# Routing, experts and the last sums of a mixture-of-experts layer in one stage

### What is the reference?

```python
logits = h @ router_w + router_b
top_v, top_e = top_k(logits, 4)
gates = softmax(top_v)
# each token through each of its four experts e:
u = h @ w1[e] + b1[e]                                  # 1024 -> 2048
glu, lin = min(u[::2], 7), clip(u[1::2], -7, 7)
act = glu * sigmoid(1.702 * glu) * (lin + 1)
y = sum over the choices of gate * (act @ w2[e] + b2[e])   # 1024 -> 1024
out = layernorm(h * 2 ** 0.25 + y, ln2_g, ln2_b)
```

### What does the change do?

`route`, `experts` and `combine` become one stage. The last sums' buffers lie in memory of the experts (`ew_raw`, `ew_hi`, `ew_lo`, `ex_hi`, `ex_lo`, `act_hi`, `act_lo`). The norm's gain and shift, the bias and the layer's input are loaded after the last weights, and the gates' matrix is made and transposed among the last down units. The product for the further lists moves from GpSimd to VectorE and covers, for tile c, passes 1 to c only. It follows the first weight split, and the list itself follows the first expert's activation. The counters of passes are read later. Fillers (`busy`) are added and removed in places.

```diff
-            pool.wait_ge(s_b, 2)
-            pool.tensor_tensor(m.at_more[:], oh_flat.unsqueeze(2).broadcast_to([128, NK, 3 * (PASSES - 1), NE]),
-                               bc(val.rearrange("p i q f -> p i (q f)"), NE), ALU.mult).then_inc(s_b, 1)
...
+class Combine:
...
+        wide = [part[:, 2 * i:2 * i + 2, :].rearrange("p s (k d) -> p (s k) d", d=D).bitcast(F32) for part in (m.w_hi, m.w_lo) for i in range(2)]
+        few = [part[:].rearrange("p k q -> p (k q)").bitcast(F32) for part in (m.x_hi, m.x_lo, m.act_hi, m.act_lo)]
+        self.rows = [lambda k: few[k]] + [lambda k, w=w: w[:, k, :] for w in wide]
...
+    def load_fixed(self, sp):
+
+        sp.dma_start(self.lng, self.t["ln2_g"][0].partition_broadcast(128)).then_inc(self.s_gain, 16)
+        sp.dma_start(self.lnb, self.t["ln2_b"][0].partition_broadcast(128)).then_inc(self.s_gain, 16)
+        sp.dma_start(self.b2, self.t["moe_b2"][0]).then_inc(self.s_b2, 16)
+
+    def load_x1(self, sp, c):
+        a, R = self.tiles[c]
+        sp.dma_start(self.x1[0:R, c, :], self.x1d[a:a + R]).then_inc(self.s_x1[c], 16)
+
+    def load_rows(self, sp):
+
+        for c, (a, R) in enumerate(self.tiles):
+            src = self.ybuf[TOPK * a:TOPK * (a + R)].rearrange("(q k) d -> q k d", k=TOPK)
+            if c == 0:
+                for k in range(TOPK):
+                    sp.dma_start(self.few[k][0:R], src[:, k, :]).then_inc(self.s_rows[c], 16)
+            else:
+                sp.dma_start(self.wide[c - 1][0:R], src).then_inc(self.s_rows[c], 16)
+
...
+    def turn_gates(self, pe):
+        pe.wait_ge(self.s_gg, 2)
+        for c, (a, R) in enumerate(TILES):
+            last = pe.transpose(self.m.bank[0:NE, 6 + c // 4, (c % 4) * 128:(c % 4) * 128 + R], self.G[0:R, c, :], self.m.ident[0:R, 0:R])
+        last.then_inc(self.s_gt, 1)
+
+    def sums(self, pe, yfree):
+        bank, GT = self.m.bank, self.m.GT
+        pe.wait_ge(self.s_gt, 2)
+        pe.wait_ge(self.s_b2, 16)
+
+        def shift(c):
+            a, R = self.tiles[c]
+            for h in range(2):
+                pe.matmul(bank[0:R, 2 * (c % 4) + h, :], GT[:, a:a + R], self.b2[:, h * 512:(h + 1) * 512], start=True, stop=False)
+        for c in range(2):
+            shift(c)
+        busy(pe, self.m, 7, 80)
+        for c, (a, R) in enumerate(self.tiles):
+            if c == 2:
+                yfree(pe)
+            if c >= 4:
+                pe.wait_ge(self.s_r, c - 3)
+            if c >= 2:
+                shift(c)
+            pe.wait_ge(self.s_pk, 2 * c + 2)
+            self.landed(pe, c)
+            for k in range(2):
+                for h in range(2):
+                    last = pe.matmul(bank[0:R, 2 * (c % 4) + h, :], self.pick[0:R, c, k, 0:R], self.rows[c](2 + k)[0:R, h * 512:(h + 1) * 512],
+                                     start=False, stop=(k == 1))
+            last.then_inc(self.s_mm, 1)
+
...
+            x = x1[0:R, c, :]
+            dve.wait_ge(self.s_x1[c], 16)
+            self.landed(dve, c)
+            dve.wait_ge(self.s_mm, c + 1)
+            link(dve.scalar_tensor_tensor(x.rearrange("p (h n) -> p h n", h=2), x.rearrange("p (h n) -> p h n", h=2), ALPHA,
+                                          self.m.bank[0:R, 2 * (c % 4):2 * (c % 4) + 2, :], ALU.mult, ALU.add))
+            link(dve.scalar_tensor_tensor(x, self.rows[c](0)[0:R], self.gates[0:R, self.TURN[c], 0:1], x, ALU.mult, ALU.add))
+            dve.scalar_tensor_tensor(x, self.rows[c](1)[0:R], self.gates[0:R, self.TURN[c], 1:2], x, ALU.mult, ALU.add).then_inc(self.s_r, 1)
...
+def more_items(m, c):
+
+    first = TOPK * (c * (c - 1) // 2)
+    return m.at_more[:, first:first + TOPK * c].rearrange("p (k q) f e -> p k q f e", q=c)
+
+
+def experts(nc, m, t, o, x1d, s_w, s_g, s_go):
+
...
+            sp.dma_start(b1_raw, t["moe_b1"][0].rearrange("e (q n) -> (e q) n", n=512)).then_inc(s_b1, 16)
+            for k in range(RAW):
+                sp.dma_start(tile_memory(m, k, False), up_tile(t, 0, k)).then_inc(s_w[k], 16)
+            sp.wait_ge(s_b1l, 1)
+            for part, src in enumerate((b1h, b1l)):
+                sp.dma_start(b1d[part].rearrange("e (q n) -> (e q) n", n=512), src).then_inc(s_b1s, 16)
+            sp.wait_ge(s_b1s, 32)
             bias_rows(sp, 0)
...
+            sp.wait_ge(s_lo, tail * 12 + 8)
+            last_stage.load_fixed(sp)
+            for c in range(NT):
+                if c % 2 == 0:
+                    sp.wait_ge(s_lo, tail * 12 + 9 + c // 2)
+                last_stage.load_x1(sp, c)
+            sp.wait_ge(s_st, tail * 16 + 16)
+            last_stage.load_rows(sp)
+            last_stage.store(sp)
...
-            pool.wait_ge(s_ix, 2)
+            pool.wait_ge(s_ix, 4)
+            pool.wait_ge(s_cnt, 1)
+            tail = pool.value_load(counts[0:1, 2:3], min_val=NE - 1, max_val=ITEMS - 1)
...
+            last.then_inc(s_t, 1)
+            busy(pe, m, 4, 40)
             rows_T(1)
             pe.wait_ge(s_pick, 1)
+            pe.wait_ge(s_free, 1)
             up_bias(1)
...
-                if k == 6:
-                    for i in range(NT * TOPK):
-                        R = TILES[i // TOPK][1]
-                        last = pe.matmul(m.bank[:, 4, 0:384], m.at_rank[0:R, i, :], m.at_more[0:R, i].rearrange("p f e -> p (f e)"),
-                                         start=(i == 0), stop=(i == NT * TOPK - 1))
-                    last.then_inc(s_more, 1)
             rows_T(2)
-            busy(pe, m, 5, 20)
+            pe.wait_ge(s_more_in, 1)
+            for c in range(NT - 1, 0, -1):
+                R = TILES[c][1]
+                for k in range(TOPK):
+                    last = pe.matmul(m.bank[:, 5, 0:96 * c], m.at_rank[0:R, TOPK * c + k, :],
+                                     more_items(m, c)[0:R, k].rearrange("p q f e -> p (q f e)"),
+                                     start=(c == NT - 1 and k == 0), stop=(c == 1 and k == TOPK - 1))
+            last.then_inc(s_more, 1)
             activated_T(1)
-            pe.wait_ge(s_ix, 2)
+            pe.wait_ge(s_ix, 4)
+            pe.wait_ge(s_cnt, 1)
+            tail = pe.value_load(counts[0:1, 2:3], min_val=NE - 1, max_val=ITEMS - 1)
...
                 down_unit(8 + h, h)
+                if h == 2:
+                    last_stage.turn_gates(pe)
+
+            def yfree(eng):
+                eng.wait_ge(s_ye, tail * 2 + 4)
+            last_stage.sums(pe, yfree)
 
...
+            dve.tensor_tensor(m.at_item[:], oh_flat.unsqueeze(2).broadcast_to([128, NK, 3, NE]), bc(fields, NE), ALU.mult).then_inc(s_items, 1)
...
+            for i in range(0, NK, 5):
+                dve.tensor_tensor(m.at_rank[:, i:i + 5, :], bmid(iota, 5), bc(rank[:, i:i + 5], 128), ALU.is_equal).then_inc(s_a, 1)
+            dve.wait_ge(s_b1h, 1)
+            dve.tensor_tensor(b1l, b1_raw, b1h, ALU.subtract).then_inc(s_b1l, 1)
+            dve.wait_ge(s_t, 1)
+            slot_indices(dve, link, s_ix, m, [m.bank[:, 3, 32 * f:32 * f + 32].unsqueeze(1) for f in range(3)], 0, NE, lg.rearrange("p c e -> p (c e)"))
+            dve.wait_ge(s_ct, 1)
+            made(dve.memset(cm[:, 1:2], 1.0))
+            dve.tensor_reduce(cm[:, 0:1], m.bank[:, 2, 0:32], AX.X, ALU.max).then_inc(s_free, 1)
+            dve.wait_ge(s_free, 1)
+            low(0, 1)
...
+            dve.tensor_copy(counts, cm).then_inc(s_cnt, 1)
+            link(dve.tensor_tensor(val, fields.unsqueeze(2).broadcast_to([128, NK, PASSES - 1, 3]), bc(at_pass, 3), ALU.mult))
+            for c in range(1, NT):
+                made(dve.tensor_tensor(more_items(m, c).rearrange("p k q f e -> p k (q f) e"),
+                                       oh[:, c].unsqueeze(2).broadcast_to([128, TOPK, 3 * c, NE]),
+                                       bc(val[:, TOPK * c:TOPK * c + TOPK, 0:c].rearrange("p k q f -> p k (q f)"), NE), ALU.mult))
+            rows_low(1)
+            for p in range(1, 11):
                 low(p, p + 1)
-                if p == 3:
-                    rows_low(1)
-                if p == 9:
-                    dve.wait_ge(s_more, 1)
-                    found = m.bank[:, 4, 0:384].rearrange("p (q f e) -> p q f e", f=3, e=NE)
-                    slot_indices(dve, linker(dve, s_ixs), s_ix, m, [found[:, :, f, :] for f in range(3)], NE, ITEMS - NE, m.route[:, 0:384])
+                if p == 4:
+                    dve.wait_ge(s_ee, 1)
+                    link(dve.tensor_reduce(gs, gates, AX.X, ALU.add))
+                    link(dve.reciprocal(gs, gs))
+                    link(dve.tensor_tensor(gates, gates, bc(gs, TOPK), ALU.mult))
+                if p in (3, 6):
+                    i, j = (4, 12) if p == 3 else (12, 20)
+                    made(dve.tensor_tensor(m.at_rank[:, i:j, :], bmid(iota, j - i), bc(within[:, i:j], 128), ALU.is_equal))
+            seen()
+            dve.sem_inc(s_more_in, 1)
             dve.wait_ge(s_use, 8)
             clip()
             product(1)
             rows_low(2)
             activated_low(1)
```

(245 more changed lines are left out.)

105 lines of the change are left out of this document (5 added, 100 removed).

### What did one profiled run look like?

How to read it: one execution, slowest core, us unless ns; L and a number is a source line. 1 busy time by engine, 2 the same in 40 slices (tenths; PEclk the granted TensorE clock), 3 DMA queues, 4 the chain that set the end, 5 groups by cost and what they waited for, 6 DMA issues and landing times. The chain is left out here.

```text
span 2590.3 us, 36336 instructions
## 1 busy us (share of the span) xinstructions
PE 2317.7 (89%) x13736; PEld 2017.4 (78%) x13736; DVE 1788.2 (69%) x1625; ACT 1357.9 (52%) x1287; POOL 320.8 (12%) x195
## 2 busy tenths in 40 slices
PE   7988898698889898698968999999999999999975
PEld 7978787698767797698846888888888888888861
DVE  2246456569563454536467999999999999999966
ACT  2235454363342462133215777777777777777741
POOL 0001002035000000100230111111111111111110
PEclk9989998899987998798978999999999999999996
DMA  3312227661444634174236999999999999999955
GB/s 119 106 50 89 74 87 197 212 185 34 143 140 123 184 102 141 57 253 136 70 134 252 368 387 398 389 388 389 381 389 394 392 385 387 388 386 388 399 196 216
DMA packets 290092, 615.66 MB, mean 238 GB/s; under 512 B 23172, under 2 KB 183472, under 8 KB 256476
## 3 DMA queue, kind: packets, MB, share of 16 engines
q1 hardware_dynamic: 259276, 554.74, 58.8%
q0 software_dynamic: 9504, 34.61, 3.4%
q10 hardware_dynamic: 21216, 24.95, 2.8%
HBM read 550.25 MB, written 66.45 MB: 238 GB/s over the span
## 5 line engine op out<-in xcount | busy, mean ns | idle before, releaser
L2663 DVE TENSOR_TENSOR ew_lo<-ew_raw,ew_hi 128x2048 fp32r<-128x2048 f32 x384 | 870.4, 2286 | 90.2 <-ACT ew_hi L2716 87.1
L2716 ACT CAST ew_hi<-ew_raw 128x2048 fp32r<-128x2048 f32 x384 | 732.6, 1916 | 254.7 <-PE bank L2606 202.3
L411 PE MATMUL bank<-x_hi,p_hi 128*128 128x256 f32 (+1 forms) x1184 | 367.9, 311 | 86.2 <-DVE p_lo L389 61.9
L411 PE MATMUL bank<-x_lo,p_hi 128*128 128x256 f32 (+1 forms) x1184 | 354.2, 299 | 0.0
L411 PE MATMUL bank<-x_hi,p_lo 128*128 128x256 f32 (+1 forms) x1184 | 352.7, 298 | 0.0
L411 PEld LDWEIGHTS bank<-x_hi,p_hi 128*128 128x128 f32 x1184 | 245.4, 207 | 106.7 <-issue 75.3
L2606 PE MATMUL bank<-ew_hi,ex_hi 128*128 128x512 f32 x1024 | 278.6, 394 | 5.9 <-DVE ex_lo L2668 5.9
L2606 PE MATMUL bank<-ew_hi,ex_lo 128*128 128x512 f32 x1024 | 274.9, 390 | 0.0
L2606 PE MATMUL bank<-ew_lo,ex_hi 128*128 128x512 f32 x1024 | 274.0, 389 | 0.0
L411 PEld LDWEIGHTS bank<-x_lo,p_hi 128*128 128x128 f32 x1184 | 245.2, 207 | 2.1 <-issue 2.1
L411 PEld LDWEIGHTS bank<-x_hi,p_lo 128*128 128x128 f32 x1184 | 243.6, 206 | 0.0
(11 more groups left out here) (535 smaller groups left out, 3809.4 us busy)
## 6 DMA issues: line engine op xcount, KB each, us to landing
ew_raw<-in_moe_w SPq DMA_DIRECT2D x384, 1024.0 KB, 8.3
p_raw<-in_w_in SPq DMA_DIRECT2D x74, 512.0 KB, 4.0
columns<-p_out ACTq DMA_DIRECT2D x74, 260.0 KB, 2.1
pa_w_raw<-in_w_in SPq DMA_DIRECT2D x10, 1024.0 KB, 5.1
combine_arena<-choice_out SPq DMA_DIRECT2D x4, 2048.0 KB, 18.7
mg_gate<-columns SPq DMA_DIRECT2D x24, 260.0 KB, 4.5
cs_kv<-in_cache_kv_w SPq DMA_DIRECT2D x3, 2048.0 KB, 10.7
rows<-p_rows ACTq DMA_DIRECT2D x20, 256.0 KB
```

The costliest lines, as they stand in the source:

```text
L411: last = pe.matmul(out[:, 0:b - a], w[:, i % 3, k, :], x[:, k, a:b], start=(k == 0 and j == 0), stop=(k == KT - 1 and j == 2))
L2663: dve.tensor_tensor(m.w_lo[:, p % RING, :], m.raw[:, p % RAW, :], m.w_hi[:, p % RING, :].bitcast(F32), ALU.subtract).then_inc(s_lo, 1)
L2716: act.copy(m.w_hi[:, p % RING, :], m.raw[:, p % RAW, :]).then_inc(s_hi, 1)
```

### What were the times without the change?

| what | value |
|---|---|
| three runs, us | 2598.64, 2583.37, 2591.08; median 2591.08 |
| the profiled execution, us | 2592.18, its span 2590.3 |
| mean granted clock of TensorE | 0.933 |
| busy share of the span | PE 89%, PEld 78%, DVE 69%, ACT 52%, POOL 12% |
| L2663 DVE, the low part of a weight tile, x384 | mean 2286 ns |
| L2716 ACT, the high part of a weight tile, x384 | mean 1916 ns |
| 1327 to 1361 us (routing): busy us | PE 12.38, DVE 31.68, ACT 3.70, POOL 14.79; clock 0.60 |
| 1411 to 2513 us (expert loop): busy us | PE 1098.43, DVE 1013.59, ACT 826.28; clock 1.00 |
| 2526 to 2540 us: busy us | PE 11.77, DVE 1.56; clock 0.50 |
| 2550 to 2590 us: busy us | PE 16.38, DVE 34.35; clock 0.74 |

### Faster or slower?

Faster: a run takes 0.71% less time than it did.

| kernel | median us | runs | range us |
|---|---|---|---|
| before | 2593.5 | 7 | 2583.37 to 2603.11 |
| changed | 2575.3 | 7 | 2572.59 to 2579.85 |

The ratio is 0.9929, 95% interval 0.9912 to 0.9946: faster by 18 us, where 21.5 us were forecast. The profiled execution of the changed kernel took 2574.22 us, its span is 2572.1.

The account below looks back on a forecast made before the run. Where the change acts, chains of dependent work with idle engines between them bound the kernel, not throughput. The loop 17 us earlier plus 4.5 us at the end made 21.5 us: 2569 us, range 2557 to 2580.

Parts of the forecast that it names:

- the four operations: VectorE in routing: one-element operations after the slot lists took 14.48 us, while the wide product ran on GpSimd.
- The first expert product: End of routing: with the product on VectorE, a shorter list chain and one weight split first, about 1355, 18.5 us sooner.
- 2 us of waiting for the gather and the fillers: Ahead of the first expert product: 2 us allowed for the gather and 40 fillers.
- The warm clock of the first unit: First expert: its first unit finds a warm clock and 20 list products leave; together about 5 us more gain.
- The later lists: Before the loop: second lists follow the first activation, TensorE waits, 20 fillers are gone; about 6.5 us back.
- The fillers at the end: Ahead of the last sums: 80 fillers take 18.5 us, so the first tile's sums end near 2539.5, hardly earlier.
- The second tile: Last sums, tile 1: with the clock full it no longer waits 3.69 us; 4.5 us saved.
- The rival that the clock falls at the end: After the last product: shifts and fillers take 45 us, each tile's sums 7; about 2597 us, no chance of its own.

### Why was the prediction right, and where it was off?

The direction and the range were right: 2575.3 us were measured, 2569 forecast, between 2557 and 2580.

- **Main cause.** The largest part of the gain comes from taking the wide product for the further lists off GpSimd. In the kernel before it was the last long work of routing: 7680 elements per partition, 13.12 us, until 1359.80. Beside it one operation of VectorE on a single element per partition took 13.9 us and ended with it; its like took 0.16 us. With that product alone moved to VectorE and halved, in the three old stages, the four operations took 0.74 us, the first expert product came 9.1 us sooner, and the kernel took 2584.36 us, ratio 0.9951 (0.9935 to 0.9967); by the trace that is 10.6 of the change's 19.7 us between the start of routing and the last vector operation. In these 10.6 us are also the shorter list sums on TensorE, 1.92 us for 3.52.
- **VectorE's standstill alone isn't what it cost.** The prediction told the loss by VectorE's four operations. But the old stage ended for all engines together, and GpSimd's product ended only 0.7 us before VectorE's last operation of routing (1360.48). So even an unhindered VectorE would have let the next stage begin hardly sooner; this is argued from the times, as no run has the one without the other. The Trainium skill says in "SBUF — State Buffer", section "Who interferes with whom", that a VectorE instruction with two inputs in SBUF contends with a GpSimd instruction that reads SBUF, and that the contention is an exclusive lock. The trace agrees in who waited and until when: the held operation reads two SBUF columns, and it ended within 0.1 us of the product. It doesn't show how the wait began, as the held operation is recorded from 1345.94 and the product from 1346.68.
- **The first expert product was forecast 18.5 us sooner and came 19.1 us sooner,** or 19.9 counted from the start of routing. 9.1 of them are the product. 4.5 are the row split behind one weight split instead of four, by a kernel with both in the old stages. 4.1 are the shorter way to the first list of slots (13.6 us from TensorE's first filler of routing to the list's end, 17.8 before). No run separates the rest, 2.2 us, which holds the stage boundary. The prediction added up VectorE's work from the list on and 2 us of waiting for the gather and the fillers. VectorE did wait, 2.26 us; so in the changed kernel its product runs in the shadow of the fillers and doesn't delay the first expert product.
- **The warm clock of the first unit missed.** The prediction counted on TensorE's first expert unit at full clock, for 5 us together with the list products that leave the first expert. In the changed kernel's trace the first two groups of four products took 2.07 and 1.74 us, about as cold (near half clock) as before (2.08 and 1.91), at a granted clock of 0.62. From the first expert product to the end of the first expert's eight units passed 23.6 us instead of 27.7, so the term is 4 us, and 3.52 of it are the list products; that it came near 5 without the warm clock is luck. In the kernel without fillers at the end, whose code is the same up to there, one execution had the first products at 1.19 and 1.08 us and a clock of 1.00, and the eight units took 22.1 us. So the term of 5 us can hold, and whether it does changes from one execution to another; what decides it isn't shown. The idle time between the fillers and the first product doesn't: from the fillers' end to that product passed 3.8 us in that execution and 3.2 in the changed kernel's. The loop's first products were cold too (2.08 us, 1.20 before), which was not in the sum.
- **The later lists gave 6 us back, as forecast (6.5).** From the end of the eight units to the first bias of the loop passed 13.3 us, 7.1 before. That bias waited for VectorE's indices behind the first activation, and TensorE was idle for 5.50 us just ahead of it. With the indices made ahead of that activation, the idle time was 1.86 us and the loop began 3.8 us sooner; a difference that the trace shows and that the measured times (ratio 0.9936 against 0.9929) don't resolve. The other part of the 6 us wasn't tested.
- **The fillers at the end were read rightly, and sized a little low.** The prediction had the 80 fillers (products without use) ahead of the last sums eat up what earlier rows gain: they were put at 18.5 us and took 19.69. So the first sum came 27.0 us after the last product, 26.8 before, though the rows were requested 7 us sooner after that product than before. The second tile gained 3.6 us, not 4.5. Without the fillers the kernel took 2570.44 us and the second tile began 10.5 us sooner, with the clock at 0.50 in the first tile's sums. With 20 it took 2561.79 us, ratio 0.9874 (0.9848 to 0.9901), and the second tile began 13.2 us sooner. That is where most of what one stage could bring at the end went: the fillers that hold the clock up outlast the wait that they should fill. With none, TensorE waited only 5.71 us for the rows.
- **The rival that the clock falls at the end,** so that the shifts (the bias sums ahead of the fillers) and the fillers take 45 us, did not come about: they took 3.81 and 19.69 us, at a clock of 0.99 and 0.92. What a fallen clock costs there showed when the fillers were left out: the first tile's sums took 7.0 us instead of 3.6, and the kernel was still not slower.
- **The rest.** Of the 17.8 us at the loop's start, 16.1 are left when the last product ends; the cold first products of the loop and five transposes of the gates among the last products (0.71 us) lie between. The time from the last vector operation to the end of the span grew from 3.6 to 4.35 us. None of these was counted, and 18 us were measured for the 21.5 of the sum.
